# Scores written to two PSUM banks by turns, and the blocks of the later projections spread beside them

**Profiler page.** One profiled execution on the slowest core, in us unless ns is written; L12 is line 12 of the kernel. 1 busy time (PEld: TensorE's weight loads), 2 busy tenths in 40 slices (PEclk: granted clock), 3 DMA queues, 4 the chain that ended last, 5 costly groups with the idle time before them and its releaser, 6 DMA issues. The chain is left out here.

```text
span 3483.5 us, 31771 instructions
## 1 busy us (share of the span) xinstructions
PE 2978.8 (86%) x8213; PEld 1422.8 (41%) x8213; DVE 2094.0 (60%) x4836; ACT 1488.4 (43%) x4133; POOL 2081.6 (60%) x2162
## 2 busy tenths in 40 slices
PE   8997899789988989698977987789878897798976
PEld 6753545344434444353433433343334332352221
DVE  2475667755586556764586557664676567554463
ACT  3315533365346433563246433563347333533232
POOL 1006565656676666656666666666666666656665
PEclk9998999899999999999999999999989999879998
DMA  8429999999999999999999999999999999999998
GB/s 299 151 76 344 332 352 366 381 387 375 361 382 377 373 356 382 366 374 359 361 360 378 368 367 379 345 373 365 374 359 378 367 369 348 379 334 362 346 366 320
DMA packets 362223, 1218.58 MB, mean 350 GB/s; under 512 B 44012, under 2 KB 70605, under 8 KB 360749
## 3 DMA queue, kind: packets, MB, share of 16 engines
q0 software_dynamic: 308288, 1121.46, 85.4%
q1 hardware_dynamic: 25884, 62.49, 4.8%
q10 hardware_dynamic: 27872, 32.61, 2.8%
HBM read 1195.96 MB, written 21.46 MB: 349 GB/s over the span
## 5 line engine op out<-in xcount | busy, mean ns | idle before, releaser
L1249 PE MATMUL ps<-rows,diag 128*128 128x512 f32 (+2 forms) x4224 | 2061.1, 627 | 408.6 <-issue 198.8
L1675 DVE CUSTOM_DVE_ANT_0 rows<-rows,ps 128x1024 f32<-128x1024 f32 x1056 | 1258.0, 1216 | 428.1 <-DMA rows<-in_peer_u,idx 358.7
L602 POOL DMA_INDIRECT rows<-in_peer_v,idx x1056 | 1028.3, 974 | 758.3 <-PE ps L1249 288.2
L1249 PEld LDWEIGHTS ps<-rows,diag 128*128 128x128 f32 (+1 forms) x4224 | 800.6, 198 | 1501.3 <-issue 1216.8
L584 POOL DMA_INDIRECT rows<-in_peer_u,idx x1056 | 1028.2, 974 | 530.8 <-issue 299.2
L889 ACT ACTIVATE diag<-ident,act_g 128x128 f32<-128x128 f32 x1024 | 411.3, 402 | 901.4 <-PE ps L1249 401.2
L879 ACT ACTIVATE act_g<-act_g 128x1 f32<-128x1 f32 x1056 | 206.4, 195 | 623.4 <-DVE act_g L1675 340.9
L885 ACT ACTIVATE act_g<-act_g,gate 128x1 f32<-128x1 f32 x1048 | 308.6, 294 | 37.9 <-remote 3.2
L1128 PE MATMUL ps<-w_sc,r 128*128 128x512 f32 (+1 forms) x576 | 288.0, 597 | 0.9 <-DVE w_sc L1330 0.9
L999 PE MATMUL ps<-rows,bias 128*128 128x384 f32 (+1 forms) x544 | 186.1, 495 | 0.0
L1553 DVE MAX8 r<-r 128x8 f32<-128x128 f32 (+1 forms) x198 | 56.6, 328 | 193.7 <-ACT r L793 103.2
(11 more groups left out here) (292 smaller groups left out, 1965.5 us busy)
## 6 DMA issues: line engine op xcount, KB each, us to landing
bias<-in_w_in ACTq DMA_DIRECT2D x34, 512.0 KB
rows<-in_peer_u,idx POOLq DMA_INDIRECT x1056
rows<-in_peer_v,idx POOLq DMA_INDIRECT x1056
r<-proj SPq DMA_DIRECT2D x7, 1344.0 KB
w_sc<-in_w_q_t SPq DMA_DIRECT2D x8, 1024.0 KB, 8.6
proj<-staged ACTq DMA_DIRECT2D x39, 192.0 KB
rows<-in_w_in POOLq DMA_DIRECT2D x14, 512.0 KB, 3.8
w_o<-in_w_in POOLq DMA_DIRECT2D x10, 512.0 KB, 6.9
```

The costliest lines, as they stand in the source:

```text
L602: nc.gpsimd.indirect_dma_start(ring[:, slot, :], None, a["peer_v"], bass.IndirectOffsetOnAxis(ap=idx[g % 2][:, k:k + 1], axis=0), engine_s ...
L1249: last = nc.tensor.matmul(Y[j][0:m, lo:512], diag[:, n % DIAGS, 0:m], ring[:, slot, 512 * j + lo:512 * (j + 1)], start=(k == 0), stop=(k = ...
L1675: V.tensor_tensor_reduce(ring[:, slot, :], ring[:, slot, :], hn_u, 1.0, 0.0, ALU.mult, ALU.add, col).then_inc(S["dots"], 1)
```

**Old kernel.**

| what | before |
|---|---|
| time, median of 3 runs | 3482.32 us (3476.82 to 3486.56) |
| profiled execution, its own time / its span | 3485.29 us / 3483.5 us |
| granted TensorE clock, mean | 0.941 |
| busy: TensorE, VectorE, GpSimd, ScalarE | 86%, 60%, 60%, 43% |
| data moved, mean rate | 1218.58 MB, 350 GB/s |
| row gathers (queue 0), share of the 16 DMA engines | 85.4% |

**Reference program.**

```python
proj = rmsnorm(x) @ w_in                       # 1024 -> 22 blocks of 128 columns
mix = concat([attention, hgrn2]) @ w_o
h = x + mix
hn = rmsnorm(h)
sc = einsum('thcd,hcnd->thcn', hn @ w_q, keys)  # 2048 scores a token
eidx, gate = top 16 of 16 x 16 candidates, per head
act = gelu(einsum('thkd,td->thk', u[eidx], hn))
y = h + einsum('thk,thkd->td', gate * act, v[eidx])
```

**Modification.** The score groups write `F[0]`, `F[1]`, `F[0]`, `F[1]`, and groups 2 and 3 wait until the group two before has been copied out. `F[2]` and `F[3]` are thus free for blocks once the output projection has been read, so the first block of a period's second lot waits for `h_ready` in place of `sc_kept`. The blocks are placed anew: period 0 has 3 in its first lot in place of 4, period 1 has 2 in place of 3, periods 2 and 3 have 2 in place of 4, and the second lots start at step 61, 62, 54 and 54 in place of 77, 78, 74 and 74, beside the scores. The number of blocks in each period stays.

```diff
 BLOCK_AT = {-1: [96 + 2 * b for b in range(10)],
-            0: [28, 31, 34, 37, 77, 80, 83, 87, 91, 95, 99, 103],
-            1: [28, 32, 36, 78, 84, 90, 96, 102],
-            2: [8, 12, 16, 20, 74, 82, 90],
-            3: [8, 12, 16, 20, 74, 80, 86]}
+            0: [28, 32, 36, 61, 66, 71, 76, 81, 86, 91, 97, 103],
+            1: [28, 34, 62, 69, 76, 83, 91, 99],
+            2: [8, 14, 54, 62, 70, 78, 87],
+            3: [8, 14, 54, 62, 70, 78, 86]}
...
-        SCORE_BANK = (2, 3, 0, 1)
+        SCORE_BANK = (0, 1, 0, 1)
...
-                if p >= 0 and k == min(x for x in BLOCK_AT[p] if x > 70):
-                    pe.wait_ge(S["sc_kept"], 4 * (p + 1) + 2)
+                if p >= 0 and k == min(x for x in BLOCK_AT[p] if x > 50):
+                    pe.wait_ge(S["h_ready"], p + 2)
...
                     g, d = divmod(k - SCORE, DC)
+                    if d == 0 and g >= 2 and not is_sample(f):
+                        pe.wait_ge(S["sc_kept"], 4 * f + g - 1)
```

**Predicted.** Row gathers bound most of the kernel, TensorE only bursts. Gains of 3 us in each lot of period 0 and 3 in period 1, net nothing in periods 2 and 3, gave 3473 us; predicted 3474, range 3456 to 3491.

**Effect.** The kernel needs nearly the same time, 0.27% more.

The changed kernel takes 1.0027 times the time of the one before, with a 95% interval of 1.0018 to 1.0035 (medians 3492.88 and 3485.69 us over 42 runs each). At 3485.69 us that is 9.4 us slower, with an interval of 6 to 12 us. The median lies above the forecast's upper end of 3491 us, and on the other side of no change.

The account below looks back on a forecast made before the run.

Parts of the forecast that it names:

- the transfers bound most of the kernel: Over most of the kernel the row gathers set the time: periods of 388 us with seven blocks, 373 with none.
- TensorE is the limit only in bursts: In both lots of period 0, TensorE busy 19.04 and 20.00 of 20 us, each window losing about 5 us.
- periods 0 and 1 would give 9 us back: Fewer blocks in the first lots and wider spacing return 3 us per lot of period 0, 3 in period 1.
- The second lot of period 0: Window with TensorE busy 20.00 of 20 us and transfers at 276 GB/s; 3 us expected back.
- this overload: Beside the scores in periods 2 and 3: 3.3 us a step against 2.91 for gathers, up to 13 us behind.
- The other window that the prediction read: First lot of period 0: TensorE busy 19.04 of 20 us, transfers at 277 GB/s; 3 us expected back.
- periods 2 and 3 would come out at nothing: First lot's relief is paid for beside the scores, a lag up to 13 us partly hidden by the ring: net nothing.
- the new wait of the third and fourth score group is met: The new wait of groups 2 and 3 should be met, since the copies come steps earlier; no size given.
- The strongest way to a slower kernel: Periods 2 and 3: 13 us lag unhidden, 10 us a period reach the end, about 3493 us; slower over 0.3%: 0.21.

**Why the prediction was wrong.**

Rows are here the gathered rows of the v table, one a step, which TensorE adds two steps later, and a stretch runs between two of them on TensorE. A pass is one matmul instruction, and a block of the projection is 16 passes.

**The main cause of the measured outcome** is that in periods 0 and 1 the change moves blocks of the projection to the steps of the scores, where TensorE is full and each block costs its whole time. In period 1 TensorE's stretch beside the scores, from row 60 to row 88, grew from 86.34 to 96.18 us by two blocks. One of them came from behind the scores (rows 88 to 104), where the row transfers are the limit and a block less gives nothing back: 46.63 us before and 46.55 after, with the DMA share at 1.02 and 1.01. The other came from the first lot (rows 28 to 40), which became only 2.65 us shorter. Over rows 28 to 104 period 0 grew by 3.6 us and period 1 by 6.4. With the new steps in these two periods alone the kernel was 17 us slower than before (ratio 1.0049), with them in periods 2 and 3 alone it did not change (1.0002), and with half of the blocks' passes left out in periods 0 and 1 it was 16 us faster (0.9953).

**That the transfers bound most of the kernel and TensorE is the limit only in bursts: right in the main.** Before the change the DMA share was 1.03 and 1.02 behind the scores of periods 0 and 1, and 0.94 and 0.98 beside them. But what was called bursts is the whole stretch of the scores, 95.21 and 86.34 us long in these two periods, with TensorE busy 93.92 and 86.15 us of them.

**That periods 0 and 1 would give 9 us back, 3 in each lot of period 0 and 3 in period 1: wrong, and this is the step that failed.** The sum had the relief of the lots in it, and no price for the steps where the blocks went. The relief of the first lots came: rows 28 to 40, with one block less, took 5.87 us less in period 0 (41.02 to 35.15) and 2.65 us less in period 1 (35.82 to 33.17). The second lot of period 0, which was to give 3 us, cost time instead. The prediction had seen a window there in which TensorE was full and the transfers fell to 276 GB/s, and took the crowding of the blocks for the reason and the wider spacing for the cure. But the scores' steps ahead of that lot were full as well. Where an engine is full over a whole stretch, spacing changes nothing, and only the amount of work in the stretch counts. In the same window of 20 us after the change the transfers ran at 322 GB/s, and yet TensorE was still full, and the stretch around it was longer. Ahead of row 60 of period 0 the change put one block, for 4.49 us (rows 40 to 60). From row 60 to 88 it added one block in period 0 (257 passes for 241) and two in period 1 (242 for 210), for 3.7 and 9.8 us. The prediction had worked out just this overload (2.50 us for a step with a row and a score, somewhat under 5.6 us for a block), but for periods 2 and 3 only. In periods 0 and 1 the scores are packed closer, four pairs of passes in three steps in place of one pair a step, and there it was not worked out at all.

The other window that the prediction read, 360 to 380 us, holds the start of the first lot, with TensorE busy 19.04 of 20 us and the transfers at 277 GB/s. The low rate there does not follow the blocks: after the change 16 passes of blocks stand there in place of 25, TensorE is busy only 16.70 us, and the transfers run at 276. The windows from 360 to 380 and from 540 to 560 us after the change (length; busy of PE, PEld, DVE, ACT and POOL; granted clock; DMA share; GB/s):

```profile
360.00:380.00 20.00, 16.70 (x58) 10.45 (x59) 14.13 (x33) 11.09 (x21) 7.71 (x8) 0.91 0.78 276
540.00:560.00 20.00, 20.00 (x53) 9.88 (x52) 13.68 (x50) 5.83 (x20) 9.96 (x12) 1.00 0.92 322
```

**That periods 2 and 3 would come out at nothing: right.** Two blocks fewer in the first lot gave 7.1 us in period 2 (49.64 to 42.54 us), two more beside the scores (rows 60 to 88) took 10.3 (79.84 to 90.17), and over rows 8 to 104 the period took 282.13 us before and 282.04 after. With only these periods changed the kernel took 1.0002 times the time of before. The single trace of the changed kernel has the two periods 8.1 us shorter, which the timed runs do not bear out.

**That the new wait of the third and fourth score group is met: right.** With the banks and the waits changed and every block at its old step the ratio was 0.9998.

**The strongest way to a slower kernel, as the prediction told it, had the right mechanism in the wrong place.** It let a lag of TensorE beside the scores reach the end in periods 2 and 3, for 3493 us, and 3492.88 us was measured. The lag did reach the end, but in periods 0 and 1, so that the two numbers agree is luck.

**What the prediction missed** is the order on ScalarE. A block placed one step ahead of a score copy makes ScalarE wait for the block first (6.37 us at one place in period 0), and VectorE behind it. VectorE's waits for the scores in periods 2 and 3 rose from 40.8 to 76.9 us, by late scores and by this order together. The order cost little: with the score copies taken ahead of the blocks' copies the kernel still took 1.0023 times the time of before, although rows 88 to 104 of period 0 came down from 48.22 to 44.83 us.

Two things stay open. How much of the loss in periods 0 and 1 passes through VectorE's waits for late scores is not settled: with VectorE's work on the scores moved three steps back the ratio was 1.0022, but these waits fell only from 59.9 to 57.3 us by it. In periods 2 and 3 such waits had no price that shows: with the new steps there alone they were 72.3 us against 40.8, at a ratio of 1.0002. And the two halves of the change measured 17 and 1 us, the whole 9 us; the intervals allow it, but an interplay of the halves was not ruled out.

**What to carry to other kernels.**

Before work is moved between steps of a schedule, mark for each stretch which resource is full there; moving work into a stretch where its engine is full costs the whole of the work, however it is spaced, and it pays only if it is taken out of a stretch where that engine is full too. Work out the load of every stretch that receives work, not only of the one that comes to mind first. When the steps are chosen, look at what other engines do one step later in their own order, since a copy that must wait for the moved work holds up all that is queued behind it.

**What the runs showed of the hardware.**

Where the row gathers were the limit, the core's transfers ran at 392 to 400 GB/s with the DMA share at 1.01 to 1.03. The Trainium skill, page "DMA: Bandwidth & Descriptors", section "Bandwidth", gives 425 GB/s for one load of 16 MB with the pair's other core idle; the rows here stay 6 to 8% below that.

Where TensorE was full its stretches repeated closely: rows 60 to 88 of period 1, which hold the scores, took 96.18 us in the changed kernel and again, on another occasion, with periods 2 and 3 put back. Whole periods of one and the same schedule differed more: period 4, which the change leaves alone, took 379.8 us in the trace of the kernel before and 385.2 in that of the changed one.
